# A transformer step with paged block attention and mixture of experts: where the conditioning weights are loaded, and how the pooling state goes in and out

## What was changed

It has two parts that share code.

**Conditioning.** Only the first 4 `w_ada` units are loaded and multiplied ahead of the input projection. Behind them SP issues `w_in` units 0 and 1 into ring slots 4 and 5 at once, and units 2 and 3 into slots 2 and 3 when those are free. The K chunks of b0 then start when the ring slots 0 and 1 are free of `w_ada` (count `ada_part`), not when the sample projection has run. The other 8 `w_ada` units ("late units", j = 0 to 7) go through slots 4 and 5 beside b0, b1 and b2: `late_load` says ahead of which K or V chunk SP issues each (x = 16 b + chunk, V chunks from 8), `late_at` at which point PE does the 8 matmuls of its part, and `cols_at` where the columns and the bias follow. These use PSUM bank 7, so the prompt's pieces change to banks 6, 5, 6, 5: now z2 waits for ACT's copy of z0 and z3 for that of z1, and in b2 and b3 z0 and z1 wait for one more root than before. ACT copies each part in two halves of 256 columns (line 660 of the new file). The prompt's u part reads `w_in` unit 0 where it lies in slot 4; units 1, 2 and 3 are loaded again into `wbuf`, unit 1 as before in b0, the other two behind V chunk 7 of b1 and b2. The bias comes as 48 columns with the gains and is broadcast by DVE.

**Pooling state.** History is loaded in one DMA of 1,920 contiguous bytes a partition by SP in the front, and POOL places it with 4 copies. The new state is gathered by POOL in 5 copies into a tile and stored by SP in one DMA of 2,160 contiguous bytes a partition, behind K chunk 3 of b1. DVE's wait on `stored` goes; ACT waits for the store in the V phase of b2.

Smaller edits: tiles are laid over others to make room (`cT`, `scT`, `first`, `gix`, `six`), and one clearing moves from POOL at the start to DVE in the routing.

The diff, cut to what bears on time:

```diff
+        late_parts = [part[:, 256:512], mS[:, 0:4, :].rearrange("p k t -> p (k t)")]
...
+        late_load = (2, 12, 16, 22, 27, 33, 38, 43)
+        late_slot = (5, 5, 4, 5, 4, 5, 4, 5)
+        late_nth = (1, 2, 1, 3, 2, 4, 3, 5)
+        late_at = {(0, "q", 3): 0, (0, "v", 5): 1, (1, "q", 2): 2, (1, "q", 7): 3, (1, "v", 4): 4,
+                   (2, "q", 2): 5, (2, "q", 7): 6, (2, "v", 4): 7}
+        cols_at = {(0, "q", 4): 0, (0, "v", 6): 1, (1, "q", 3): 2, (1, "v", 0): 3, (1, "v", 5): 4,
+                   (2, "q", 3): 5, (2, "v", 0): 6, (2, "v", 5): 7}
...
-            w_ada = d["w_ada"]
-            with sp.Fori(0, 3) as it:
-                for u in range(4):
-
-                    sp.wait_ge(s["ada_part"], 4 * it + u + 1)
-                    sp.dma_start(ring[:, u * U:(u + 1) * U], w_ada[ds(4 * it + u, 1), :, :].rearrange("a p n -> (a p) n")).then_inc(w_full[u], 16)
-
-            w_in = d["w_in"]
+            w_ada, w_in = d["w_ada"], d["w_in"]
             for u in range(4):
-                sp.wait_ge(s["ada_part"], 4 + 9 + u)
-                sp.dma_start(ring[:, u * U:(u + 1) * U], w_in[u]).then_inc(w_full[u], 16)
-            sp.wait_ge(s["small"], 80)
+                sp.dma_start(ring[:, u * U:(u + 1) * U], w_ada[u]).then_inc(w_full[u], 16)
+            for u in range(2):
+                sp.dma_start(ring[:, (4 + u) * U:(5 + u) * U], w_in[u]).then_inc(win_full[u], 16)
+            sp.dma_start(big[:, 5640:5640 + 4 * NB * HIST], d["hist"]).then_inc(s["late_in"], 16)
+            for u in (2, 3):
+
+                sp.wait_ge(s["ada_part"], u + 1)
+                sp.dma_start(ring[:, u * U:(u + 1) * U], w_in[u]).then_inc(win_full[u], 16)
+            sp.wait_ge(s["small"], 64)
+
+            def late_ada(x):
+                if x not in late_load:
+                    return
+                j = late_load.index(x)
+                if j == 0:
+                    sp.wait_ge(s["zS"], 1)
+                elif j == 2:
+                    sp.wait_ge(s["zP"], 4)
+                else:
+
+                    sp.wait_ge(s["ada_part"], 4 + (1 if j == 1 else j - 1))
+                i = late_slot[j]
+                sp.dma_start(ring[:, i * U:(i + 1) * U], w_ada[4 + j]).then_inc(ada_full[i], 16)
 
...
+                    late_ada(16 * b + c)
+                    if b == 0 and c in (0, 2):
+
+                        sp.wait_ge(s["ada_part"], 1 + c // 2)
+                    if b == 0 and c == 4:
+
+                        sp.wait_ge(s["zS"], 2)
                     sp.wait_ge(s["kv_used"], 2 * NCH * b + c + 1)
                     for g, pg in enumerate(at_):
                         sp.dma_start(kslot[c][:, g, :, :], d["kT"][ds(pg, 1), :, :, :].rearrange("a p j s -> (a p) j s"))\
                             .then_inc(kv_full[c], 16)
-                    if b < 4 and c == 3:
-                        if b == 0:
-
-                            sp.wait_ge(s["h_scaled"], 1 + KT)
-                        else:
-
-                            sp.wait_ge(s["zP"], 4 * b)
-                        sp.dma_start(wbuf[:, :], w_in[b]).then_inc(s["w2_full"], 16)
+                    if b == 0 and c == 3:
+
+                        sp.wait_ge(s["h_scaled"], 1 + KT)
+                        sp.dma_start(wbuf[:, :], w_in[1]).then_inc(s["w2_full"], 16)
+                    if b == 1 and c == 3:
+
+                        sp.wait_ge(s["tails_staged"], 5)
+                        sp.dma_start(o["poolS"], tails).then_inc(s["stored"], 16)
...
+                    late_ada(16 * b + NCH + c)
 
                     sp.wait_ge(s["kv_used"], 2 * NCH * b + NCH + c + 1)
                     for g, pg in enumerate(at_):
                         sp.dma_start(vslot[c][:, g, :], d["v"][ds(pg, 1), :, :].rearrange("a p n -> (a p) n"))\
                             .then_inc(kv_full[c], 16)
+                    if b in (1, 2) and c == 7:
+
+                        sp.wait_ge(s["zP"], 4 * b + 4)
+                        sp.dma_start(wbuf[:, :], w_in[b + 1]).then_inc(s["w2_full"], 16)
...
+            pool.wait_ge(s["late_in"], 16)
+            for g in range(4):
+                pool.tensor_copy(uxs[:, g, :, 0:HIST], hist[:, g, :, :]).then_inc(s["hist_placed"], 1)
+            pool.wait_ge(s["hist_placed"], 4)
 
...
+            tv = tails.rearrange("p (g b t) -> p g b t", g=4, b=NSEQ)
+            for g in range(4):
+                pool.tensor_copy(tv[:, g, 1:NSEQ, :], uxs[:, g, :, NQ:US]).then_inc(s["tails_staged"], 1)
+            pool.tensor_copy(tv[:, :, 0, :], uX[:, :, NP:NP + HIST]).then_inc(s["tails_staged"], 1)
+            pool.wait_ge(s["tails_staged"], 5)
...
-        hbank = [B[3]] * 2 + [B[5], B[6], B[7], B[3]] * 2
+        hbank = [B[3]] * 2 + [B[5], B[6], B[5], B[3]] * 2
         pool_at = {("q", 2): 0, ("q", 6): 1, ("v", 0): 2, ("v", 4): 3}
         pairs = [(j, i) for j in range(4) for i in range(4)]
-        zbank = [B[5], B[6], B[7], B[5]]
+        zbank = [B[6], B[5], B[6], B[5]]
...
-            for g in range(4):
-                act.dma_start(uxs[:, g, :, 0:HIST], d["histT"][g * 128:(g + 1) * 128, :, :]).then_inc(s["late_in"], 16)
...
+                    if (b, kind, c) in late_at:
+                        j = late_at[b, kind, c]
+                        act.wait_ge(s["ada_part"], 5 + j)
+                        for h in range(2):
+                            act.activation(late_parts[h], B[7][:, 256 * h:256 * h + 256], ACT.Copy).then_inc(s["ada_copied"], 1)
...
+                                act.wait_ge(s["stored"], 3 * 16)
...
-                if b == 0:
-
-                    act.wait_ge(s["zP_out"], 4)
-                    act.wait_ge(s["zS_out"], 4)
-                    act.wait_ge(s["late_in"], 4 * 16)
-                    act.dma_start(o["poolT"].rearrange("(g p) b t -> p g b t", p=128)[:, :, 0, :],
-                                  uX[:, :, NP:NP + HIST]).then_inc(s["stored"], 16)
-                    for g in range(4):
-                        act.dma_start(o["poolT"][g * 128:(g + 1) * 128, 1:NSEQ, :], uxs[:, g, :, NQ:US])\
-                            .then_inc(s["stored"], 16)
...
+            def ada_add(u, bank):
+                dve.wait_ge(s["ada_cols"], u + 1)
+                dve.tensor_tensor(modT[:, 4 * u:4 * u + 4, :], bank[:, 0:4 * NSEQ].rearrange("p (c s) -> p c s", s=NSEQ),
+                                  bcol[:, 4 * u:4 * u + 4].unsqueeze(2).to_broadcast([128, 4, NSEQ]), ALU.add)\
+                    .then_inc(s["ada_done"], 1)
+            for u in range(4):
+                ada_add(u, B[2 + u % 2])
+
+            dve.wait_ge(s["ada_done"], 6)
...
+                    if (b, kind, c) in cols_at:
+                        ada_add(4 + cols_at[b, kind, c], B[7])
                     if b == 1 and (kind, c) in pool_at:
-                        if (kind, c) == ("q", 2):
-
-                            dve.wait_ge(s["stored"], 7 * 16)
                         pooling(pool_at[kind, c])
...
+            def ada_part(bank, w):
+                for k in range(KT):
+                    j = k % 4
+                    last = pe.matmul(bank[32 * j:32 * j + 32, :], scT[:, NSEQ * k:NSEQ * k + 32], w[:, k, :], start=k < 4, stop=k >= 4)
+                last.then_inc(s["ada_part"], 1)
+
...
                 for i in units:
-                    pe.wait_ge(w_full[i], 16 * 4)
+                    pe.wait_ge(win_full[i], 16)
                 for k in range(KT):
                     for h, i in enumerate(units):
-                        last = pe.matmul(B[5 + n][64 * h:64 * h + 64, :], hS[:, k, :], slot[i][:, k, :],
+                        last = pe.matmul(B[5 + n][64 * h:64 * h + 64, :], hS[:, k, :], slot[(4, 5, 2, 3)[i]][:, k, :],
                                          start=k == 0, stop=k == KT - 1)
                 last.then_inc(s["zS"], 1)
...
+                if i in (4, 8):
+
+                    pe.wait_ge(s["hroot"], i - 1)
...
+                    if (b, kind, c) in cols_at:
+                        j = cols_at[b, kind, c]
+                        pe.wait_ge(s["ada_copied"], 4 + 2 * j + 2)
+                        for i in range(4):
+                            last = pe.matmul(B[7][:, NSEQ * i:NSEQ * (i + 1)], late_parts[i // 2][:, 128 * (i % 2):128 * (i % 2) + 128],
+                                             C["sel"], start=True, stop=True)
+                        last.then_inc(s["ada_cols"], 1)
+                    if (b, kind, c) in late_at:
+                        j = late_at[b, kind, c]
+                        pe.wait_ge(ada_full[late_slot[j]], 16 * (late_nth[j]))
+                        pe.wait_ge(s["ada_done"], 6 + j)
+                        ada_part(B[7], slot[late_slot[j]])
...
-                        if m == 0:
-                            pe.wait_ge(s["w2_full"], 16 * (b + 1))
-                            if b:
-
-                                pe.wait_ge(s["zP_out"], 4 * b)
-                        if m in (1, 2) and b >= 2:
-
```

(14 more changed lines are left out.)

125 lines of the change are left out of this document (56 added, 69 removed).

## What the kernel has to compute

```
mod = silu(c) @ w_ada + b_ada              # 9 rows of c: the prompt and 8 sequences; w_ada is 1024 x 6144
sh1, sc1, gt1, sh2, sc2, gt2 = split(mod, 6)
h = rmsnorm(x) * (1 + sc1) + sh1
u, q, k, v = split(h @ w_in, 4)            # w_in is 1024 x 2048
q, k = rmsnorm per head
u_ext = concat(pool_hist, u)               # pool_hist: the last 15 rows of u of each sequence
y_pool = pool_mix(u_ext) ; state out = last 15 rows of u_ext
y_attn = attention, each query over its own tokens and its 3 best blocks of 256 cached tokens
x = x + gt1 * (concat(y_pool, y_attn) @ w_out)
h2 = rmsnorm(x) * (1 + sc2) + sh2
x = x + gt2 * experts(h2)                  # top 2 of 8 experts in the best of 4 groups, 32 experts in all
```

## The kernel as it stood

| | us |
|---|---|
| median of 3 runs | 1169.25 (1168.26 to 1169.28) |
| the profiled execution, its own time | 1170.9 |
| its span, first to last instruction | 1169.1 |
| front, until b0 starts | 110.4 |
| b0, b1, b2, b3 | 53.0, 88.5, 56.9, 56.3 |
| b4 to the end of the experts | from 365.1 |

### One profiled run, no edit

The page is one execution under the profiler, slowest core; times in us unless marked ns, Lnnn a source line. Parts: engine busy times, 40 slices in busy tenths (PEclk is TensorE's granted clock), DMA queues, the critical chain, the costliest instruction groups (busy, mean ns, idle before and its releaser), DMA issues.

```text
span 1169.1 us, 19346 instructions
## 1 busy us (share of the span) xinstructions
PE 901.2 (77%) x7028; PEld 459.2 (39%) x7028; DVE 312.7 (27%) x708; ACT 325.7 (28%) x984; POOL 100.3 (9%) x157
## 2 busy tenths in 40 slices
PE   4767963989898676799993799877777777777773
PEld 2332341344444443445343454444343344433432
DVE  0134310446454556442437100000000000000005
ACT  3121240264646556442443112101111111111101
POOL 0000000210000000000000212111111111111110
PEclk9878997899999798899996799999999999999995
DMA  9999989398989998897875499999999999999957
GB/s 364 428 427 348 362 290 266 111 335 314 360 306 368 370 385 308 275 359 265 287 294 210 159 424 426 427 425 426 428 426 425 426 429 426 426 425 428 425 226 249
DMA packets 121234, 410.80 MB, mean 351 GB/s; under 512 B 28474, under 2 KB 33211, under 8 KB 106067
## 3 DMA queue, kind: packets, MB, share of 16 engines
q1 hardware_dynamic: 104050, 395.05, 86.7%
q0 software_dynamic: 5424, 9.46, 2.2%
q10 hardware_dynamic: 11696, 5.50, 1.7%
HBM read 402.33 MB, written 15.74 MB: 358 GB/s over the span
## 4 chain that ended last, share of the span: by engine, by line
DMA 42%; PE 39%; DVE 7%; SPq 5%; ACT 3%; issue 3%; ACTq 1%; DVEq 0%; POOLq 0%; POOL 0%
DMA ring<-in_w_up 31%; PE bank L1445 8%; PE bank L1289 7%; PE bank L1347 5%; PE bank L1210 3%; DMA ring<-in_w_ada 3%; PE bank L1218 3%; SPq L284 2%; PE bank L1292 2%; DMA out_poolT<-uxr 2%; PE bank L1466 2%; DMA wbuf<-in_w_in 2%; PE bank L1238 2%; DMA ring<-in_w_in 2%; DVE ring L916 1%
## 5 line engine op out<-in xcount | busy, mean ns | idle before, releaser
L1445 PE MATMUL bank<-ring,big 128*64 128x256 f32 x2048 | 235.5, 384 | 72.6 <-DMA ring<-in_w_up 42.1
L1445 PEld LDWEIGHTS bank<-ring,big 128*64 128x64 f32 x2048 | 149.1, 138 | 171.1 <-DMA ring<-in_w_up 54.0
L1466 PE MATMUL bank<-ring,big 128*64 128x512 f32 x512 | 116.9, 598 | 15.2 <-ACT big L757 15.2
L755 ACT ACTIVATE big<-bank 128x256 f32<-128x256 f32 x32 | 12.3, 385 | 386.9 <-PE bank L1445 386.9
L1210 PE MATMUL bank<-ring,part 128*32 128x512 f32 x512 | 72.2, 660 | 33.4 <-ACT big L575 33.3
L575 ACT ACTIVATE big<-bank 128x256 f32<-128x256 f32 x128 | 47.9, 380 | 172.0 <-DVE big L840 152.0
L1097 DVE TENSOR_TENSOR big<-big,bank 128x256 f32<-128x256 f32 x32 | 13.5, 421 | 303.2 <-ACT big L755 303.2
L1289 PE MATMUL bank<-hP,wbuf 128*128 128x512 f32 x192 | 87.1, 607 | 1.2 <-DMA wbuf<-in_w_in 1.2
L1218 PE MATMUL bank<-ring,big 128*16 128x128 f32 x2048 | 70.2, 279 | 0.6 <-DMA ring<-in_v 0.2
L593 ACT ACTIVATE big<-big,ebias 128x256 f32<-128x256 f32 x128 | 63.5, 499 | 16.9 <-DVE ebias L865 16.9
L1466 PEld LDWEIGHTS bank<-ring,big 128*64 128x64 f32 x512 | 34.2, 136 | 77.4 <-issue 54.6
(11 more groups left out here) (275 smaller groups left out, 898.1 us busy)
## 6 DMA issues: line engine op xcount, KB each, us to landing
ring<-in_kT SPq DMA_DIRECT2D x256, 256.0 KB, 4.9
ring<-in_v SPq DMA_DIRECT2D x256, 256.0 KB, 7.4
ring<-in_w_gate SPq DMA_DIRECT2D x32, 2048.0 KB, 27.4
ring<-in_w_up SPq DMA_DIRECT2D x32, 2048.0 KB, 27.5
ring<-in_w_down SPq DMA_DIRECT2D x32, 2048.0 KB, 27.3
ring<-in_w_ada SPq DMA_DIRECT2D x12, 2048.0 KB, 16.1
ring<-in_w_in SPq DMA_DIRECT2D x4, 2048.0 KB, 16.9
wbuf<-in_w_in SPq DMA_DIRECT2D x4, 2048.0 KB, 10.3
```

What stands on the lines that cost most here:

```text
L1445: last = pe.matmul(B[1 + w][64 * f:64 * f + 64, 0:256], xv[:, c, h, :], wv[:, k, 256 * f:256 * f + 256], start=k == 0, stop=k == KT - 1)
L1466: last = pe.matmul(B[4 + p][64 * h:64 * h + 64, :], av[:, c, f, :], wv[:, k, 512 * h:512 * h + 512], start=k == 0, stop=k == FF // 128 - 1)
```

## Measured

The kernel now needs 3.4% less time.

| | us |
|---|---|
| before, median of 4 runs | 1169.06 (1168.26 to 1169.28) |
| after, median of 4 runs | 1128.31 (1126.38 to 1132.51) |
| ratio after / before, 95% interval | 0.9657 (0.963 to 0.9685) |
| after, the profiled execution and its span | 1128.41, 1125.4 |

The change is 3.4% faster. The forecast was 1126.5 in a range of 1112 to 1145; the result lies in it, 1.8 us above the forecast. A second measurement of the same kernel, beside experiments 9 to 11, gave 1129.11 (1127.9 to 1133.11), so a microsecond between two medians says nothing here.

A forecast was written before the change was run, and what follows sets the result against it. DMA was taken to bound the front and PE the sequences. The terms -39.2 + 5.8 - 32.5 + 7.5 + 11.1 + 4.5 = -42.8 us, off the median 1169.25, gave 1126.5, range 1112 to 1145.

The forecast's parts named there:

- Front: Ahead of b0: eight conditioning units fewer at 4.9 us each, b0 starts at 71.2; -39.2 us.
- b0: Late part and columns lie on PE in both K and V phases, 2 x 2.9; +5.8 us.
- The stalls of b1: b1's K phase: stalls of 19.3 and 10.5 us and the slow clock behind them go; -32.5 us.
- b2: Late parts, columns and bank waits: K phase +8.2, V phase +2.9; +11.1 us.
- The wait ahead of the columns: b2's K phase, at ("q", 3): PE idle for about 2 us, released by ACT's late copy.
- b3: No late unit; bank waits of z0 (+0.95), z2 (+3.1) and z3 (+1.4); +4.5 us.
- The late work in b1: b1: z0 later by 2.7, part ahead of z3 1.9, columns at ("v", 0) 0, later part and columns 2.9; +7.5 us.
- From b4 to the end: b4 to the end of the span: taken as a block that only shifts; 804.0 us as before.
- K and V late: Rival: K and V chunks come late, b1 and b2 grow by 11.5 and 7.0 us; 1145; chance 0.13.
- Late work hides: Rival: PE's parts, columns and bank waits fall into idle time, 28.9 us of additions vanish; 1098; chance 0.07.
- The store still holds b1: Rival: POOL's copies or the one store slow, SP's K chunks from 4 on held; at most 15.3 us, 1142; chance 0.03.
- Late units late: Rival: PE's parts wait for late units to land, stopping b0 to b2, 8 x 16.1 = 129 us; 1255; chance 0.03.

The follow-up runs named there:

- experiments 9 to 11: Changed kernel with b2's late part and z0 copy earlier (1125.38); that plus other b3 banks (1119.97); that plus earlier V parts in b1, b2 (1117.64 us).
- experiment 6: Changed kernel with the 8 matmuls of each late unit's part done twice; 1141.71 us.
- experiment 3: Changed kernel with its one contiguous store issued by ACT between b0 and b1, not by SP; 1128.61 us.
- experiment 4: Changed kernel with the staged state stored in 60-byte runs by 4 DMAs that ACT issues between b0 and b1, DVE not waiting; 1153.29 us.
- Experiment 1: Kernel before with the pooling state's part of the change alone; conditioning units and PSUM banks as before; 1143.17 us.
- kernel 7: Changed kernel without the 8 loads of late units, their semaphores raised at once; 1132.0 us.
- kernel 2: Changed kernel with the old pooling state, so the conditioning part alone; 1163.52 us.
- experiment 8: Changed kernel with other PSUM banks for the prompt's v pieces in b3 alone (7, 6, 5, 7); 1122.63 us.
- kernels 3 to 7: Those of experiment 3, experiment 4, experiment 6 and kernel 7, plus the changed kernel with its state stored in 60-byte runs by 4 SP DMAs (1139.43 us).

## Afterwards

### Why the prediction was right, and where its steps were not

**Front: -38.8 us for -39.2.** PE starts the first and the second pass of the sample projection at 44.51 and 54.88, released by DMA as in the earlier trace rows; that is 39.2 and 38.8 us earlier. Timeline of PE, kernel after:

```profile
44.51 8.57 PE L1209 MATMUL bank<-ring,hS 128*64 128x512 f32 x32 [6.97 <-DMA ring<-in_w_in]
...
54.88 7.09 PE L1209 MATMUL bank<-ring,hS 128*64 128x512 f32 x32 [1.80 <-DMA ring<-in_w_in]
```

Eight units at 4.9 us each was right. Nothing else came late: what the first pass waits for last is still the load of `w_in`, not the norm.

**b0: +5.2 for +5.8.** Parts and columns lie on PE in both phases, as forecast; experiment 6 shows it for the parts. The term was 0.3 us too high for each, since it added up the durations of rows that overlap: in the rows of b1 below the next instruction starts 1.7 us behind a part and 0.9 us behind the first of its columns, together 2.6 and not 2.9. (The 23.4 us for all eight units is a slip for 23.2 and stands in no sum.)

**The stalls of b1.** On the whole change b1 lost 25.7 us for a forecast of 25.0 (-32.5 and +7.5). Experiments 3 and 4 show the cause, the short runs. Experiment 1 shows what the step left out: the -32.5 us belong to the pooling part only together with the earlier load of `w_in`. The text named the releaser of the earlier trace rows, where z0 of b2 waits 1.22 us for `wbuf<-in_w_in`, and took it as a wait of b2 alone; I did not ask whether the same load would be next behind the stall of b1. The change moved that load ahead for another reason, so the sum held by luck; as a price of the pooling part by itself it was 5 us too high. The unit is in its place when z0 wants it in the kernel after: PE goes from the columns into z0 without a gap. Timeline of PE, K phase of b1, which answers the earlier trace rows:

```profile
132.77 1.07 PE L1246 MATMUL bank<-ring,part 128*32 128x512 f32 x8 [0.98 <-ACT big L611]
133.63 1.93 PE L1185 MATMUL bank<-ring,tblS 128*32 128x512 f32 x16
135.35 1.07 PE L1246 MATMUL bank<-ring,part 128*32 128x512 f32 x8
136.34 0.61 PE L1296 MATMUL bank<-cst,part 128*128 128x9 f32 x4
136.81 0.59 PE L1296 MATMUL bank<-cst,hS 128*128 128x9 f32 x4
137.26 7.11 PE L1336 MATMUL bank<-hP,wbuf 128*128 128x512 f32 x16
```

z0 stands 7.5 us behind the start, for 7.7 forecast. The wait of 0.98 us for ACT is the 1 us that the prediction took off for four chunks in a row.

The Trainium skill (DMA: Bandwidth & Descriptors, "Issuing engines are not separate DMA queues") has issuing as usually small beside the transfer. It holds for the long store in experiment 3: 0.37 us on ACT, and 5.9 us until it has landed. It fails for the stores in runs of 60 bytes in a full queue in experiment 4: the last three of four held ACT for 20.9 us, and they take 26.8 us to land.

**b2: +10.9 for +11.1, by other steps.** Timeline of PE, kernel after, K phase of b2:

```profile
197.57 8.80 PE L1336 MATMUL bank<-hP,wbuf 128*128 128x512 f32 x16 [1.79 <-ACT kP L588]
206.30 1.06 PE L1246 MATMUL bank<-ring,part 128*32 128x512 f32 x8
207.18 1.90 PE L1185 MATMUL bank<-ring,tblS 128*32 128x512 f32 x16
208.90 1.04 PE L1246 MATMUL bank<-ring,part 128*32 128x512 f32 x8
209.90 0.61 PE L1296 MATMUL bank<-cst,part 128*128 128x9 f32 x4
210.37 0.59 PE L1296 MATMUL bank<-cst,hS 128*128 128x9 f32 x4
210.82 7.11 PE L1336 MATMUL bank<-hP,wbuf 128*128 128x512 f32 x16
...
221.10 7.13 PE L1336 MATMUL bank<-hP,wbuf 128*128 128x512 f32 x16 [1.32 <-ACT kP L684]
```

z2 waits 1.32 us, as forecast (1.3). The wait ahead of the columns, forecast as about 2 us, is not there. What is there is a z0 of 8.80 us. The same place in kernel 7:

```profile
198.34 7.10 PE L1335 MATMUL bank<-hP,wbuf 128*128 128x512 f32 x16 [1.78 <-ACT kP L587]
...
210.66 0.61 PE L1295 MATMUL bank<-cst,part 128*128 128x9 f32 x4 [1.65 <-ACT hS L659]
```

With z0 at full pace the wait stands where it was forecast, 1.65 us for about 2; kernels 3 and 4 have the same two waits within 0.01 us. ACT's copy sets when the columns run, and the slow z0 only uses up the wait: b2 takes 67.7 us in kernels after and 7 alike. So the step was right, and a slow piece of 1.7 us cost nothing there. It costs where nothing waits behind it: in kernels 2 and 3 it was z1, behind the columns, that ran slow (10.00 us in the row of kernel 2), and b2 took 71.1 and 69.4 us.

**b3: +6.1 for +4.5.** z0, z2 and z3 wait 1.79, 1.94 and 1.31 us; the waits of z2 and z3 were forecast as 2 and 1.4. The 1.6 us more are z2's 8.83 us (the row is shown at experiment 8): behind the wait the granted clock was 0.66 between 285 and 290 us, and here nothing takes it up. In kernels 3 to 7, where all pieces of b3 ran at 7.1 us, b3 took 60.7 us, for 60.8 forecast. The term left out was the pace of a piece behind a bank wait, which the text did price behind the two long stalls.

**The late work in b1.** Against kernel 1, which has none, the V phase (from the first matmul behind z3 to b2's start) takes 21.6 us for 18.7: the forecast 2.9, with the columns at ("v", 0) at nothing, though PE's gap of 1.58 us is still 1.39 long. Several small gaps went instead. The K phase takes 41.2 us for kernel 1's 42.4; without the 5.0 us of the late unit that is +3.8, for 4.6 forecast.

**From b4 to the end: -1.3 us for 0.** Within what other profiles show in this stage: kernels 1 to 6, which change nothing behind b3, take 801.4 to 806.4 us.

**The rivals.** K and V late (1145): did not happen, and experiment 7 shows that DMA's extra load costs nothing, though its share is full. Late work hides (1098): fell by experiment 6. The store still holds b1 (1142): no gap there; POOL's five copies end at 115.7, and SP issued the store at 125.11. Late units late (1255): PE waited for none.
